# A decoder layer's inference step: k and v of the prompt stored in 128-byte pieces, loads in another order, steps moved

**Trace summary.** How to read it: one execution, slowest core, us unless ns; L and a number is a source line. 1 busy time by engine, 2 the same in 40 slices (tenths; PEclk the granted TensorE clock), 3 DMA queues, 4 the chain that set the end, 5 groups by cost and what they waited for, 6 DMA issues and landing times.

```text
span 282.2 us, 6112 instructions
## 1 busy us (share of the span) xinstructions
PE 270.9 (96%) x2155; PEld 238.1 (84%) x2155; DVE 197.1 (70%) x451; ACT 155.2 (55%) x355; POOL 72.3 (26%) x86
## 2 busy tenths in 40 slices
PE   8999989999999999999899999999899999999992
PEld 3799988998997887999687999998799976767892
DVE  4785886598844425925649789899979894927773
ACT  5974578532693323178885466555364562718621
POOL 4546503300311140233033452433450510000000
PEclk9999999999999999999999999999999999999998
DMA  7968997269897888740445017022007504040043
GB/s 244 327 191 209 263 257 175 74 185 277 243 321 226 268 283 246 240 136 16 150 147 162 2 45 217 1 70 82 0 2 266 201 1 151 0 150 2 19 174 123
DMA packets 37602, 43.39 MB, mean 154 GB/s; under 512 B 2963, under 2 KB 32659, under 8 KB 37572
## 3 DMA queue, kind: packets, MB, share of 16 engines
q1 hardware_dynamic: 36626, 40.25, 47.7%
q0 software_dynamic: 944, 2.75, 3.5%
q10 hardware_dynamic: 2, 0.00, 0.0%
HBM read 39.59 MB, written 3.41 MB: 152 GB/s over the span
## 4 chain that ended last, share of the span: by engine, by line
PE 74%; DVE 12%; ACT 9%; issue 3%; DVEq 0%; POOL 0%; ACTq 0%; POOLq 0%
PE Z L1442 11%; PE Z L1447 11%; PE Z L1443 11%; PE T L1360 3%; PE S L1484 3%; DVE probs L1241 3%; PE O L1583 2%; PE Z L1398 2%; PE O L1519 2%; PE S L1398 2%; PE S L1399 2%; PE Z L1400 2%; PE S L1400 2%; PE Z L1399 2%; DVE pT_lo L1247 2%
## 5 line engine op out<-in xcount | busy, mean ns | idle before, releaser
L1442 PE MATMUL Z<-act_hi,w_hi 128*128 128x288 f32 (+1 forms) x344 | 89.6, 293 | 0.4 <-ACT zvs L856 0.3
L1443 PE MATMUL Z<-act_lo,w_hi 128*128 128x288 f32 (+1 forms) x344 | 88.2, 288 | 0.0
L1442 PEld LDWEIGHTS Z<-act_hi,w_hi 128*128 128x128 f32 x344 | 64.8, 188 | 2.6 <-issue 1.6
L1443 PEld LDWEIGHTS Z<-act_lo,w_hi 128*128 128x128 f32 x344 | 64.8, 188 | 0.0
L691 POOL TENSOR_TENSOR w_lo<-w_raw,w_hi 128x1024 fp32r<-128x1024 f32 x16 | 38.2, 2391 | 62.4 <-ACT w_hi L779 62.4
L1447 PE MATMUL Z<-act_hi,w_lo 128*128 128x256 f32 (+1 forms) x336 | 48.9, 288 | 0.0
L1447 PEld LDWEIGHTS Z<-act_hi,w_lo 128*128 128x128 f32 x336 | 44.8, 188 | 0.0
L779 ACT ACTIVATE w_hi<-w_raw 128x1024 fp32r<-128x1024 f32 x32 | 33.6, 1052 | 17.0 <-DMA w_raw<-in_w_out 9.9
L1010 DVE TENSOR_TENSOR w_lo<-w_raw,w_hi 128x1024 fp32r<-128x1024 f32 x15 | 18.1, 1212 | 16.2 <-ACT w_hi L779 16.2
L923 ACT ACTIVATE probs<-S,nmax 128x128 f32<-128x128 f32 (+3 forms) x32 | 16.6, 524 | 22.8 <-DVE nmax L1231 21.5
L1118 DVE STREAM_TRANSPOSE kT<-k_ring 128x1024 f32<-128x1024 f32 x16 | 19.7, 1237 | 0.7 <-PE S L1484 0.5
(11 more groups left out here) (271 smaller groups left out, 549.7 us busy)
## 6 DMA issues: line engine op xcount, KB each, us to landing
w_raw<-in_w_in SPq DMA_DIRECT2D x11, 1024.0 KB, 7.2
k_ring<-in_cache_k SPq DMA_DIRECT2D x64, 128.0 KB, 3.2
v_ring<-in_cache_v SPq DMA_DIRECT2D x64, 128.0 KB, 4.2
w_raw<-in_w_out SPq DMA_DIRECT2D x8, 512.0 KB, 4.4
x_sb<-in_x_prompt SPq DMA_DIRECT2D x4, 512.0 KB, 6.0
x_res<-in_x_prompt SPq DMA_DIRECT2D x4, 512.0 KB, 4.8
out<-y_sb SPq DMA_DIRECT2D x8, 256.0 KB, 2.0
w_raw<-in_w_in SPq DMA_DIRECT2D x2, 512.0 KB, 6.5
```

Source lines behind the costliest of these rows:

```text
L1442: mm(out, wh[:, k, :], act_hi[:, k, cols], start=(k == 0), stop=False)
L1443: mm(out, wh[:, k, :], act_lo[:, k, cols], start=False, stop=False)
```

**Starting point.**

- time, median of 3: 285.27 us (284.8 to 286.75)
- profiled execution: time, span: 283.96 us, 282.2 us
- TensorE busy: 270.9 us, 96% of the span
- VectorE, ScalarE, GpSimd busy: 197.1, 155.2, 72.3 us
- DMA: 37602 packets, 43.39 MB
- granted TensorE clock, mean: 0.997

**Reference program.**

```python
def group_layer_norm(v, g):                      # groups of 64 channels
    mu, var = mean(v), mean((v - mu) ** 2)       # within the group
    return (v - mu) * rsqrt(var + LN_EPS) * g

def moba(q, k, v, past_k, past_v):
    # 8 query heads, 4 kv heads of 64; blocks of 256 keys; each query takes the best 3 fully past
    # blocks by q . mean(k over block), and its own block (causal inside it)
    return softmax(q @ k_chosen.T * 64 ** -0.5) @ v_chosen

def layer(x):                                    # 512 prompt tokens; 8 sequences x 4 sample tokens
    z = rms_norm(x, g_pre) @ w_in                # (tokens, 1024) @ (1024, 3072)
    q, k, v, ga, u, vs, gg = split(z, [512, 256, 256, 512, 512, 512, 512])
    att = moba(q, k, v, cache_k[page_table], cache_v[page_table])   # 1024 past keys, sample tokens only
    vn = group_layer_norm(gelu(vs), g_sgu)
    gm = gelu(u) * (tril(w_spatial[g]) @ vn + b_spatial[g])         # chunks of 128 tokens, 8 groups
    mix = concat(att * silu(ga), gm * silu(gg))
    y = x + rms_norm(mix @ w_out, g_post)        # (tokens, 1024) @ (1024, 1024)
    return y, k, v, vn                           # k, v: new rows of the cache, (tokens, 4, 64)
```

**Change tried.** Before, TensorE turned k and v of each token tile to token rows (`KVN` 0 to 3), ScalarE copied them to `kvn`, GpSimd stored k and v rows from there, and ScalarE and VectorE split v into `v_st`. After, VectorE turns `kv32` in place in blocks of 32 by 32 (`KVB`); GpSimd stores each of the four 128-channel tiles with four DMAs in pieces of 32 floats (`KVD`; v behind halves 24 and 25, k behind 34 and 35), reads v back from the output in token rows (`VLD`, behind half 27), and one ScalarE and one VectorE instruction split all of v (`VST`, behind half 29). `KVN` 4, the sample tokens, stays. The other parts: page groups 2 and 3 of k are turned two halves later, and later page groups are loaded no earlier than 3.5 halves ahead of their use; the third weight pair is loaded ahead of page groups 2 and 3; the loads of x tiles 2 to 4 are issued only when x tile 1 has landed; the first three projections wait for the pieces of x as they use them; the group norm's `VSN` steps of tiles 2, 3 and 4 move from behind halves 28, 29 and 31 to 27, 28 and 29; the first four `DPV` of the second round move together behind half 31; `WB` moves from behind half 7 to 8; and in the half with the first `SP`, the order of `SP`, `PN`, `PPV` and `PTR` is another.

```diff
--- before.py
+++ after.py
@@ -88,32 +88,38 @@
         side.setdefault(n, []).extend(steps)
 
 
-    for m, h in enumerate((3, 4, 5, 6, 10, 11, 12, 13, 15, 16, 17, 18, 21, 22, 23, 24)):
+    for m, h in enumerate((3, 4, 7, 8, 10, 11, 12, 13, 15, 16, 17, 18, 21, 22, 23, 24)):
         after(h, ("KTR", m))
     after(6, ("WT",))
-    after(7, ("WB",))
+    after(8, ("WB",))
     after(9, ("DSC", 0), ("DSC", 1))
     after(12, ("KOW",))
     after(14, ("DSC", 2), ("DSC", 3), ("DOWN",))
     after(15, ("OWN",), ("DSM", 0))
     after(17, ("DEX", 0))
-    after(16, ("KVN", 4), ("KVN", 0))
-    for n, h in enumerate((17, 20, 22)):
-        after(h, ("KVN", 1 + n))
+    for j in range(4):
+        after(10 + 2 * j, ("KVB", j))
+    after(16, ("KVN", 4))
+    after(24, ("KVD", 2))
+    after(25, ("KVD", 3))
+    after(27, ("VLD",))
+    after(29, ("VST",))
+    after(34, ("KVD", 0))
+    after(35, ("KVD", 1))
     after(19, ("DPT", 0))
     after(20, ("DSC", 4), ("DSC", 5), ("DPV", 0, 0), ("DPV", 0, 1))
     after(22, ("DPV", 0, 2), ("DPV", 0, 3))
     after(24, ("DPV", 0, 4), ("DPV", 0, 5))
     after(28, ("DEX", 1))
-    for n, h in enumerate((24, 25, 28, 29)):
+    for n, h in enumerate((24, 25, 27, 28)):
         after(h, ("VSN", n))
     after(25, ("DSC", 6), ("DSC", 7), ("DPV", 0, 6), ("DPV", 0, 7))
     after(26, ("DOD", 0), ("DSM", 1))
     after(28, ("DOT", 0))
     after(30, ("DPT", 1))
     for pg in range(8):
-        after(31 + pg // 2, ("DPV", 1, pg))
-    after(31, ("VSN", 4))
+        after(31 if pg < 4 else 31 + pg // 2, ("DPV", 1, pg))
+    after(29, ("VSN", 4))
     after(32, ("LN",))
     for n, tt in enumerate((4, 0, 1, 2, 3)):
         after(33 + 2 * n, ("LNM", tt))
@@ -123,14 +129,20 @@
     first = 30
     for h in range(first, 2 * NT):
         u = h - first
-        if h in [2 * TILE_OF["gg", gp] + 3 for gp in range(3)]:
-            after(h, ("SP", (h - 3) // 2 - TILE_OF["gg", 0]))
+        spread = [gp for gp in range(3) if h == 2 * TILE_OF["gg", gp] + 3]
+        for gp in (spread if spread != [0] else []):
+            after(h, ("SP", gp))
         if u < len(UNITS):
-            after(h, ("PSC", u), ("PN", u))
-        if 1 <= u < len(UNITS) + 1:
-            after(h, ("PTR", u - 1))
-        if 2 <= u < len(UNITS) + 2:
-            after(h, ("PPV", u - 2))
+            after(h, ("PSC", u))
+        if spread == [0]:
+            after(h, ("SP", 0), ("PN", u), ("PPV", u - 2), ("PTR", u - 1))
+        else:
+            if u < len(UNITS):
+                after(h, ("PN", u))
+            if 1 <= u < len(UNITS) + 1:
+                after(h, ("PTR", u - 1))
+            if 2 <= u < len(UNITS) + 2:
+                after(h, ("PPV", u - 2))
         after(h, ("ZE", h // 2, h % 2))
         if 2 <= u < len(UNITS) + 2:
             after(h, ("ATT", u - 2))
@@ -296,7 +308,7 @@
         y_sum = place("y_sum", [SMP, 2, 512], fp32, R_Q + 26624)
 
         R_V = region(4096 + 8192 + 10240)
-        kvn = place("kvn", [P, 2, 512], fp32, R_V)
+        v_tok = place("v_tok", [P, 4, KVW], fp32, R_Z + 2 * ZB + 2 * TOK * 4)
         ln_sq = place("ln_sq", [P, 512], fp32, R_V)
         g_sgu_bc = place("g_sgu_bc", [P, 512], fp32, R_V + 2048)
         w2_hi = place("w2_hi", [P, 2, D], f32r, R_V + 4096)
@@ -410,7 +422,7 @@
         k_in = [sem(f"k_in{n}") for n in range(4)]
         v_in = [sem(f"v_in{n}") for n in range(4)]
 
-        stored_kv = [sem("stored_kv0"), sem("stored_kv1")]
+        stored_k, stored_v, v_back, kv_turned = (sem(n) for n in ("stored_k", "stored_v", "v_back", "kv_turned"))
         stored_kvs = sem("stored_kvs")
         stored, stored_sgu = sem("stored"), sem("stored_sgu")
 
@@ -610,18 +622,22 @@
             page_ids = {}
             load_first(0)
             load_first(1)
+            sp.wait_ge(x_in[1], 16)
             for tt in (2, 3, 4):
                 sp.dma_start(x_sb[0:ROWS[tt], tt, :], x_src[tt]).then_inc(x_in[tt], 16)
             sp.dma_start(pages_i[:, :], page_table.rearrange("(o b) p -> o (b p)", o=1)).then_inc(pages_in, 16)
             load_w(1)
             sp.wait_ge(pages_in, 16)
-            for m in range(4):
-                load_k(m)
+            load_k(0)
+            load_k(1)
+            load_w(2)
+            load_k(2)
+            load_k(3)
             queue = []
-            for m in range(2, NW // 2):
+            for m in range(3, NW // 2):
                 queue.append((6.1 if m == 3 else 2 * (2 * m - 4) + 0.1 if 2 * m < NT + 6 else 2 * NT + 1, load_w, m))
             for m in range(4, 16):
-                queue.append((HALF_BEFORE["KTR", m - 4] + 0.5, load_k, m))
+                queue.append((max(HALF_BEFORE["KTR", m - 4] + 0.5, HALF_BEFORE["KTR", m] - 3.5), load_k, m))
             for m in range(16):
                 if m < 4:
                     queue.append((13.8 + 1.3 * m, load_v, m))
@@ -647,8 +663,8 @@
 
             sp.wait_ge(stored, 16 * 2 * TT)
             sp.wait_ge(stored_sgu, 16)
-            for n in range(2):
-                sp.wait_ge(stored_kv[n], 2 * 32)
+            sp.wait_ge(stored_k, 8 * 16)
+            sp.wait_ge(stored_v, 8 * 16)
             sp.wait_ge(stored_kvs, 32)
 
 
@@ -721,18 +737,26 @@
                 kind = s[0]
                 if s == ("Z", TILE_OF["u", 0], 1):
 
-                    pool.wait_ge(vst_done, 4)
-                    pool.wait_ge(stored_kv[1], 2 * 32)
                     pool.dma_start(g_sgu_bc[:, :], g_sgu[0:1, :].broadcast_to([P, 512])).then_inc(gsgu_in, 16)
                 elif kind == "Z" and next_split(*s[1:]) is not None and lo_by(next_split(*s[1:])) == "pool":
                     split_lo(next_split(*s[1:]))
                 elif kind == "KVN":
-                    tt = s[1]
-                    src = kvn[:, tt % 2, :] if tt < 4 else kv_s[:, :]
                     pool.wait_ge(t_free["act"], freed(T_FREED_BY, T_OF[s])[1])
-                    landed = stored_kv[tt % 2] if tt < 4 else stored_kvs
-                    pool.dma_start(kv_rows(k_prompt, k_sample, tt), src[:, 0:KVW]).then_inc(landed, 16)
-                    pool.dma_start(kv_rows(v_prompt, v_sample, tt), src[:, KVW:2 * KVW]).then_inc(landed, 16)
+                    pool.dma_start(kv_rows(k_prompt, k_sample, 4), kv_s[:, 0:KVW]).then_inc(stored_kvs, 16)
+                    pool.dma_start(kv_rows(v_prompt, v_sample, 4), kv_s[:, KVW:2 * KVW]).then_inc(stored_kvs, 16)
+                elif kind == "KVD":
+                    j = s[1]
+                    out, landed = (k_prompt, stored_k) if j < 2 else (v_prompt, stored_v)
+                    rows = out[0, 0].rearrange("(b j) h d -> j b (h d)", j=32)
+                    pool.wait_ge(kv_turned, j + 1)
+                    for a in range(4):
+                        at = P * (j % 2) + 32 * a
+                        pool.dma_start(rows[:, :, at:at + 32], kv32[32 * a:32 * a + 32, j, 0:SEQ].rearrange("p (b i) -> p b i", i=32))\
+                            .then_inc(landed, 16)
+                elif kind == "VLD":
+                    pool.wait_ge(t_full, T_OF["KVN", 4] + 1)
+                    pool.wait_ge(stored_v, 8 * 16)
+                    pool.dma_start(v_tok[:, :, :], v_prompt[0, 0].rearrange("(t p) h d -> p t (h d)", p=P)).then_inc(v_back, 16)
                 elif kind == "DOT" and s[1] == 1:
 
                     pool.wait_ge(dpv, 2 * PAGES)
@@ -870,14 +894,10 @@
                 elif kind == "KVN":
                     n, tt = T_OF[s], s[1]
                     R = ROWS[tt]
-                    if 2 <= tt < 4:
-                        act.wait_ge(stored_kv[tt % 2], 32)
-                        act.wait_ge(vst_done, tt - 1)
-                    take(n, (kvn[:, tt % 2, :] if tt < 4 else kv_s[:, 0:512]), T[n % 2][0:R, :])
-                    if tt < 4:
-                        act.wait_ge(t_free["act"], freed(T_FREED_BY, n)[1])
-                        nc.scalar.activation(v_st[:, tt, :, 0:HD], kvn[:, tt % 2, KVW:].rearrange("p (h d) -> p h d", h=KVH), ACT.Copy)\
-                            .then_inc(vst_hi, 1)
+                    take(n, kv_s[:, 0:512], T[n % 2][0:R, :])
+                elif kind == "VST":
+                    act.wait_ge(v_back, 16)
+                    nc.scalar.activation(v_st[:, :, :, 0:HD], v_tok[:, :, :].rearrange("p t (h d) -> p t h d", h=KVH), ACT.Copy).then_inc(vst_hi, 1)
                 elif kind == "DEX":
                     r = s[1]
                     act.wait_ge(d_bias, r + 1)
@@ -902,8 +922,6 @@
                     act.wait_ge(t_free["dve"], freed(T_FREED_BY, T_OF[s])[1])
                     if tt:
                         act.wait_ge(ssq_done, tt)
-                    else:
-                        act.wait_ge(stored_kv[0], 2 * 32)
                     nc.scalar.activation(ln_sq[0:R, :], vn[0:R, tt, :], ACT.Square).then_inc(sq_done, 1)
                 elif kind == "LN":
                     act.wait_ge(ssq_done, TT)
@@ -1085,7 +1103,9 @@
                         if g == 0:
```

(26 more changed lines are left out.)

**Effect.** Change in run time: +1.6%.

The changed kernel takes 288.9 us (median of 6, 287.7 to 290.48), the kernel before, timed beside it, 284.51 us. The ratio is 1.016, with a 95% interval of 1.0122 to 1.0198: the change made the kernel slower, by some 4.4 us. Ratios and their intervals are of fast runs alone, without those more than 1.5% above the fastest of their kernel; medians are of all runs.

The account below looks back on a forecast made before the run. TensorE, busy 96% of the span, was taken to set the time. Dropped transposes 1.7 us plus gaps of 0.7, 0.7, 0.3 and 0.4 gave 3.8, less 0.4: 3.4 us gained, 281.8 us, between 278.8 and 286.0.

Parts of the forecast that it names:

- the v split's price: Near 125 to 132 us on ScalarE and VectorE: the single larger split costs, together with later x tiles, 0.4 us.
- later x tiles at the start: At the kernel's start: x tiles come later, a cost counted within 0.4 us together with the larger v split.
- loading pages or weights earlier gains little: Middle of the kernel: TensorE did not wait for weight loads, so earlier loading by itself gains little; no size given.
- Moving the small matmul that spreads the mixing weights: TensorE's 0.8 us gap before this matmul, now one half later: 0.7 us counted as gain.
- Moving the centring ahead: TensorE's 0.8 us gap before a transpose awaiting VectorE's centring of sample rows, now two halves earlier: 0.7 us gain.
- The dropped transposes: TensorE, k and v of tokens 0 to 511: sixteen transposes go, about 0.42 us per set of four, 1.7 us gain.
- The mixing matmuls put earlier: TensorE's 0.6 us gap ahead of the first spatial matmuls, now put ahead of the normalisation: 0.4 us gain.
- The way to a slower end that was named: GpSimd: 128-byte stores over 15 us delay its weight split, stopping TensorE some 6 us: 288 us; slower overall 0.10.
- beginning with fewer x pieces: First projection: TensorE's 0.7 us gap shrinks as three of four x pieces suffice to begin; 0.3 us gain.

**Why the prediction was wrong.**

**The cause.** The forecast was a gain of 3.4 us, to 281.8 us; the changed kernel took 288.9 us against 284.5 us. The slowdown comes from steps and loads that the change moved, and not from the new way of storing k and v as such: with the moves named below undone and the new storing kept, the kernel is 2.9 us faster than the kernel before. The main cause is the split of v into high and low part, put ahead of VectorE's centring of the sample rows (the subtraction of their group means). These rows lay in the PSUM bank that TensorE's next transposes needed. TensorE idled 2.97 us, and its granted clock then lay at 0.50, the lower of its two levels (1.2 of 2.4 GHz), for some 3 us, which cost about another 1.4 us. With the order of these two steps exchanged and nothing else, the kernel took 284.34 us, the idle time was 0.65 us, and the clock stayed at 1.00. Two more moves cost less. With k page groups loaded as early as before and nothing else changed it took 285.97 us. With the v split and the loads mended it took 283.27 us; with k page groups 2 and 3 also turned two halves earlier, as before, it took 281.17 us, a step of 2.1 us, of which the profiles show 1.7 to 1.9 us; the kernel before took 284.96 us beside the one and 284.03 us beside the other, so part of the 2.1 us can be the session. The gains do not simply add, since the late v pages are not in every execution.

**The step that failed: the v split's price.** The prediction saw that the larger split of v would fall into a stretch where ScalarE is crowded, and gave it, together with later x tiles at the start, 0.4 us. The step from one projection half to the next in which it falls (30 to 31) grew by 4.38 us. The split itself takes 1.05 us on ScalarE and 1.22 us on VectorE. What counted was the next instruction on VectorE: it freed the bank of the next transposes, and TensorE stood behind it. The trace of before could tell that TensorE hangs on this instruction: it already waited 0.8 us for it, and the prediction even counted that wait as a gain of 0.7 us.

**Loads read the wrong way.** The prediction said that loading pages or weights earlier gains little. But the new line for the k loads takes the larger of the old time and 3.5 halves before use, so k groups can only come later than before. One of them moved in front of v pages, whose issue went from 93.66 to 97.57 us, and TensorE waited 2.1 us for them. Of three profiles with this line two show such a wait; of three without it none does.

**A gap closed, another opened.** Moving the small matmul that spreads the mixing weights was counted at 0.7 us, and the two steps around it did fall by 0.88 us. The page turns moved with it were given no price; TensorE waited 1.48 us for one of them, and the step in which that lies grew by 1.70 us. The turns of k and v in blocks on VectorE, 0.67 us each, were not priced either: the first stands ahead of a low part of k, for which TensorE then waited 0.5 us, and that step grew by 0.4 us. This loss belongs to the new way of storing and not to a move.

**The sample rows' gap.** Moving the centring ahead was counted at 0.7 us. Even with the v split out of its way it gave nothing: in the fastest variant (281.17 us) the third projection series started 3.11 us earlier than in the kernel before at half 27, and 2.96 us earlier at half 34. The old wait of 0.85 us was gone, but TensorE waited 0.54 us for the same centring at its new place, 0.20 and 0.21 us for steps of the prompt attention that had not held it before, and 0.79 instead of 0.42 us for another of them.

**What was right, and what was luck.** The dropped transposes were put at 1.7 us; the four steps that held them fell by 0.42, 0.46, 0.49 and 0.45 us, 1.8 us together. The mixing matmuls put earlier gave 0.30 of the 0.4 us counted. The sum of what the change gives was near too: with the three harmful moves undone (v split, k loads, k page turns, and with them the wait ahead of the x tiles) the kernel takes 281.17 us against 284.03 us, a ratio of 0.9897 (0.9842 to 0.9953). The forecast was in effect that of a change without these moves. That its sum came so near is in part luck: the 0.7 us for the centring did not come and 0.4 us were lost to the block turns, while 0.5 us came in a step that it did not name, 0.3 us of it a wait that TensorE no longer had. No variant keeps the old storing together with the other moves, so what the new storing is worth is read from the traces alone.

**The way to a slower end that was named** was not the one that came: that stores in 128-byte pieces take over 15 us and GpSimd's weight split stands behind them. A store of 64 KB in such pieces landed in 4.3 us (median, 6.1 us at most), where 128 KB in rows of 1 KB had taken 2.8 us, and GpSimd still had 7.31 us to spare before the weight split behind the read-back. The Trainium skill ("DMA: Bandwidth & Descriptors", Specifications) names 512 bytes as the least size for full rate, with a read-modify-write below it; the longer landing agrees in direction, and no run here shows the read-modify-write itself.

**The start is not settled by one profile.** The prediction counted 0.3 us for beginning with fewer x pieces, and the profile of the changed kernel showed a start 1.56 us late. Undoing the wait ahead of the x tiles left the time at 289.1 us. Of two other executions with the same start code, one was 0.60 us earlier than the kernel before at projection half 3 and the other 1.51 us later; three executions without the wait were 0.2 to 0.4 us earlier. What that part of the change is worth is open; it is below what these runs can tell.

**What to carry to other kernels.**

In a kernel where one list orders all engines and TensorE is nearly full, price a moved step by what stands behind it on its engine: ask which buffer or bank the next instruction frees, and who waits for that. A pacing rule with a maximum in it delays loads, and a delayed load delays whatever is queued behind it, so look at the neighbours in the queue too. And look at the granted clock behind a long wait of TensorE: here the wait of 2.97 us was followed by 1.4 us of further loss, while waits of 1.3 to 1.5 us elsewhere in the same execution left the clock at 1.00.

**What was not expected of the hardware.**

- The idle time of 2.97 us was followed by a stretch with a granted clock of 0.50 (137 to 140 us) in which matmuls of 288 columns started 0.24 us apart, and 0.13 us again from 140.2 us on. With the v split moved, the idle time at this place was 0.65 us and the clock of the windows around it 1.00. The three profiles with the split ahead of the centring all have a gap of 3.0 us and the fall of the clock behind it; the three with the split behind it have a gap of 0.5 to 0.7 us and no fall there. The Trainium skill ("TensorE: Matmul & The Clock Gate", HAM oscillation — how this bites in real kernels) describes such a fall behind gaps in which TensorE waits for DMAs; the trace shows it behind one gap, in which TensorE waited for VectorE.
- The landing of the first loads varies: the second weight pair let ScalarE begin at 16.23, 18.93 and 19.05 us in three profiles with the same start code.
- The many small pieces hardly show as packets. GpSimd's queue has 1216 packets after, 944 before, though k and v are now stored in 8192 pieces of 128 bytes.
